# Output and down projections in parts of 3/4 and 1/4 of the columns, and two query projections moved into the forgetting group's attention

### What does this kernel compute?

```python
h = rmsnorm(x, norm1_g[l])
qa, ka, va, qb, kb, vb, qc, kc, vc, qd, kd, vd, fd = jnp.split(h @ w_in[l], offsets, axis=-1)
o_a = dilated_mixture(to_heads(qa, H_A), to_heads(ka, H_A), to_heads(va, H_A), table_a)
o_b = moba_attn(to_heads(qb, H_B), to_heads(kb, H_B), to_heads(vb, H_B), table_b)
...
o_d = forgetting_attn(to_heads(qd, H_D), to_heads(kd, H_D), to_heads(vd, H_D), log_f)
mix = jnp.concatenate([from_heads(o_a), from_heads(o_b), from_heads(o_c), from_heads(o_d)], axis=-1)
x = x + group_rmsnorm(mix, mix_norm_g[l]) @ w_out[l]
h = rmsnorm(x, norm2_g[l])
x = x + (jax.nn.silu(h @ w_gate[l]) * (h @ w_up[l])) @ w_down[l]
return rmsnorm(x, final_g)
```

### What was edited?

- y and z are summed in parts of 384 and 128 columns (`Y_PARTS`) instead of 256 and 256. Output pieces 4 to 7 all do their first part before any does its second; the same holds for the last four down pieces, where before it was the last two.
- The query projections of groups C and A move from behind the key projections of group B to between the exponentials and the value products of group D.
- Two of the eight squares of x move from ScalarE to VectorE.
- y, the gated rows and the folded squares are turned by pairs of 64-column matmuls instead of one of 128 columns (`turn_halves`). The last chunk's turn of the gated rows comes two gate/up pieces later.

```diff
+Y_PARTS = (slice(0, 3 * HALF // 2), slice(3 * HALF // 2, 2 * HALF))
+LOW_TILES = 2 * Y_PARTS[0].stop // P
+LAST_DOWN = 4
+VECTOR_SQUARES = 2
@@ plan()
-    for half in range(2):
-        split(2 + half)
-        for k in range(half * NK // 2, (half + 1) * NK // 2):
-            step("square_x", k)
+    for k in range(VECTOR_SQUARES):
+        step("square_x", k)
+    split(2)
+    for k in range(VECTOR_SQUARES, NK // 2):
+        step("square_x", k)
+    split(3)
+    for k in range(NK // 2, NK):
+        step("square_x", k)
@@
     exp(1)
+    project_q(GROUP_C)
     project_v(GROUP_A, (0,))
     turn(0)
     turn(1)
+    turn_q(GROUP_C)
+    project_q(GROUP_A)
     project_v(GROUP_A, (1,))
     values(0)
+    turn_q(GROUP_A)
     project_v(GROUP_A, (2,))
@@
     project_k(GROUP_B, 1)
-    project_q(GROUP_C)
     project_v(GROUP_B, (0,))
-    turn_q(GROUP_C)
-    project_q(GROUP_A)
     scores(GROUP_C)
     exp(2)
     exp(3)
-    turn_q(GROUP_A)
@@
-    out(4, 0, 1)
-    out(5, 0, 1)
-    for n in (6, 7):
+    for n in (4, 5, 6, 7):
         out(n, 0)
     step("keep_y", 0)
-    out(6, 1)
+    for n in (4, 5, 6):
+        out(n, 1)
     step("turn_y", 0)
     out(7, 1)
@@
-            if c >= 1 and i == 1:
+            if c >= 1 and i == (1 if gu_width(c) == GU else 3):
                 step("turn_gu", c - 1)
@@
-    for f in range(FC - 2):
+    for f in range(FC - LAST_DOWN):
@@
-        for f in range(FC - 2, FC):
+        for f in range(FC - LAST_DOWN, FC):
             step("down", f, half)
@@ vector
+                elif e[0] == "square_x" and e[1] < VECTOR_SQUARES:
+                    k = e[1]
+                    dve.tensor_tensor(squares[k], x_raw[k], x_raw[k], ALU.mult).then_inc(squared, 1)
@@
-                    if half == 0:
-                        dve.wait_ge(z_added, 1)
+                    if half == 1:
+                        cols = half_cols(0)
+                        dve.wait_ge(z_added, 2)
@@ tensor
+            def turn_halves(bank, rows):
+                for side in range(2):
+                    mm = pe.matmul(bank[side_rows(side)], rows[:, side_rows(side)], ident, start=True, stop=True)
+                return mm
@@
-                    p, cols = PIECE_AT["down", f, 0], half_cols(half)
+                    p, cols = PIECE_AT["down", f, 0], Y_PARTS[half]
```

More of the change, by code:

```diff
@@ L570, in hybrid_layer @@
         x_own_turned = h2
-        unread_z = [mix[:, 0:HALF], mix[:, HALF:]]
+        unread_z = [mix[:, cols] for cols in Y_PARTS]
         with ExitStack() as first:
@@ L748, in half_cols, with y_width @@
             return slice(half * HALF, (half + 1) * HALF)
+        def y_width(half):
+            return Y_PARTS[half].stop - Y_PARTS[half].start
         def gate_bank(c):
@@ L765, in y_bank @@
         def y_bank(half):
-            return ps[:, SCORE + half, 0:HALF]
+            return ps[:, SCORE + half, 0:y_width(half)]
         def turned_y_bank(half):
-            return ps[:, TURN + half, 0:HALF]
+            return ps[:, TURN + half, 0:y_width(half)]
         def y_done(half):
@@ L953, in _ @@
                     act.activation(h[:, :, k, 0, :], by_tiles(x_raw[k]), ACT.Copy, scale=vector("norm1", k)).then_inc(x_hi, 1)
-                elif e[0] == "square_x":
+                elif e[0] == "square_x" and e[1] >= VECTOR_SQUARES:
                     k = e[1]
@@ L1043, in _ @@
                     act.wait_ge(y_turned, 1)
-                    for i in range(NK // 2):
+                    for i in range(LOW_TILES):
                         act.activation(h2[:, i, :], turned_y_bank(0)[:, i * OWN:(i + 1) * OWN], ACT.Copy,
@@ L1049, in _ @@
                     for half in range(2):
-                        act.activation(unread_z[half], y[:, half_cols(half)], ACT.Square,
+                        act.activation(unread_z[half], y[:, Y_PARTS[half]], ACT.Square,
                                        accum_out=y_squares[:, half:half + 1]).then_inc(y_squared, 1)
@@ L1061, in _ @@
                     act.wait_ge(z_added, half + 1)
-                    act.activation(unread_z[half], z_sum[:, half_cols(half)], ACT.Square,
+                    act.activation(unread_z[half], z_sum[:, Y_PARTS[half]], ACT.Square,
                                    accum_out=z_squares[:, half:half + 1]).then_inc(z_squared, 1)
@@ L1173, in _ @@
                     half = e[1]
-                    cols = half_cols(half)
+                    cols = Y_PARTS[half]
                     dve.wait_ge(x_rows_landed, 32)
@@ L1178, in _ @@
                 elif e == ("turn_y", 1):
-                    gain = vec[:, VECTOR_AT["norm2"]:VECTOR_AT["norm2"] + NK].rearrange("p (h j) -> p j h", h=2)[:, HALF // P:, :]
+                    gain = vec[:, VECTOR_AT["norm2"]:VECTOR_AT["norm2"] + NK].rearrange("p (h j) -> p j h", h=2)[:, LOW_TILES // 2:, :]
                     dve.wait_ge(y_turned, 2)
-                    dve.tensor_tensor(h2[:, NK // 2:, :].rearrange("p (j h) t -> p j h t", h=2),
+                    dve.tensor_tensor(h2[:, LOW_TILES:, :].rearrange("p (j h) t -> p j h t", h=2),
                                       turned_y_bank(1).rearrange("p (j h t) -> p j h t", h=2, t=OWN),
-                                      gain.unsqueeze(3).broadcast_to([P, HALF // P, 2, OWN]), ALU.mult).then_inc(y_scaled_high, 1)
+                                      gain.unsqueeze(3).broadcast_to([P, y_width(1) // P, 2, OWN]), ALU.mult).then_inc(y_scaled_high, 1)
                 elif e[0] == "norm_y":
@@ L1202, in _ @@
                     half = e[1]
-                    cols = half_cols(half)
                     dve.wait_ge(*z_done(half))
-                    dve.tensor_tensor(z_sum[:, cols], y_bank(half), y[:, cols], ALU.add).then_inc(z_added, 1)
-                    if half == 0:
-                        dve.wait_ge(z_added, 1)
+                    dve.tensor_tensor(z_sum[:, Y_PARTS[half]], y_bank(half), y[:, Y_PARTS[half]], ALU.add).then_inc(z_added, 1)
+                    if half == 1:
+                        cols = half_cols(0)
+                        dve.wait_ge(z_added, 2)
                         dve.wait_ge(gain_landed, 32)
@@ L1407, in _ @@
                     _, n, half = e
-                    p, cols = PIECE_AT["out", n, 0], half_cols(half)
+                    p, cols = PIECE_AT["out", n, 0], Y_PARTS[half]
                     wait_landed(pe, p)
@@ L1423, in _ @@
                     pe.wait_ge(turned_kept, PAIRS)
-                    for b in range(HALF // P):
+                    for b in range(y_width(half) // P):
                         block = slice(b * P, (b + 1) * P)
-                        mm = pe.transpose(turned_y_bank(half)[:, block], y[:, half_cols(half)][:, block], ident)
+                        mm = turn_halves(turned_y_bank(half)[:, block], y[:, Y_PARTS[half]][:, block])
                     mm.then_inc(y_turned, 1)
@@ L1431, in _ @@
                     for half in range(2):
-                        mm = pe.matmul(ps[:, VALUE, 0:1], fold, y_squares[:, half:half + 1], start=half == 0, stop=half == 1)
+                        for side in range(2):
+                            mm = pe.matmul(ps[side_rows(side), VALUE, 0:1], fold[:, side_rows(side)], y_squares[:, half:half + 1],
+                                           start=half == 0, stop=half == 1)
                     mm.then_inc(y_folded, 1)
@@ L1439, in _ @@
                     if c == 0:
-                        pe.wait_ge(*((y_scaled_low, i + 1) if i < NK // 2 else (y_scaled_high, 1)))
+                        pe.wait_ge(*((y_scaled_low, i + 1) if i < LOW_TILES else (y_scaled_high, 1)))
                     wait_landed(pe, p)
@@ L1451, in _ @@
                         block = slice(b * P, (b + 1) * P)
-                        mm = pe.transpose(ps[:, TURN + c % 2, block], gu_rows[c % 2][:, block], ident)
+                        mm = turn_halves(ps[:, TURN + c % 2, block], gu_rows[c % 2][:, block])
                     mm.then_inc(gu_turned, 1)
```

### Where does the old version spend its time?

One profiled execution on the slowest core, in us unless ns is written; L12 is line 12 of the kernel. 1 busy time (PEld: TensorE's weight loads), 2 busy tenths in 40 slices (PEclk: granted clock), 3 DMA queues, 4 the chain that ended last, 5 costly groups with the idle time before them and its releaser, 6 DMA issues.

```text
span 193.3 us, 3362 instructions; the slowest of 8 cores (189.5 to 193.3 us)
## 1 busy us (share of the span) xinstructions
PE 183.6 (95%) x1337; PEld 123.1 (64%) x1337; DVE 53.5 (28%) x111; ACT 62.1 (32%) x132; POOL 41.7 (22%) x62
## 2 busy tenths in 40 slices
PE   7999999999999999999999999999999999999960
PEld 3367659999886998779879875433333334666430
DVE  0276422266987003310341400111011011100021
ACT  2475950369026534101346663312000000000021
POOL 3000043999999820100001011010000000000001
PEclk9999999999999999999999999999999999999996
DMA  4999999999999991756999999999999999999802
GB/s 61 211 352 273 339 360 318 332 299 307 338 337 319 345 328 41 224 210 188 276 331 306 319 356 332 317 341 360 314 293 326 291 309 343 337 348 318 305 12 54
DMA packets 18232, 54.94 MB, mean 284 GB/s; under 512 B 2796, under 2 KB 3728, under 8 KB 18216
## 3 DMA queue, kind: packets, MB, share of 16 engines
q1 hardware_dynamic: 16744, 53.18, 85.4%
q0 software_dynamic: 848, 0.86, 1.7%
q10 hardware_dynamic: 624, 0.67, 1.3%
HBM read 54.42 MB, written 0.29 MB: 283 GB/s over the span
## 4 chain that ended last, share of the span: by engine, by line
PE 53%; issue 31%; DMA 5%; SPq 4%; ACT 2%; DVE 1%; POOL 1%; POOLq 0%; DVEq 0%; ACTq 0%
PE ps L1231 12%; PE ps L1233 10%; PE ps L1232 10%; PE ps L1238 9%; DMA raw<-in_weights 5%; SPq L841 2%; PE ps L1388 2%; PE ps L1360 2%; PE ps L1375 2%; SPq L838 2%; ACT w_hi L942 1%; ACT bias L956 1%; PE ps L1271 1%; PE ps L1403 1%; DVE w_lo L809 1%
## 5 line engine op out<-in xcount | busy, mean ns | idle before, releaser
L1239 PE MATMUL ps<-raw,h 128*64 128x128 f32 (+2 forms) x120 | 30.7, 400 | 0.0
L1238 PE MATMUL ps<-raw,h 128*64 128x128 f32 (+2 forms) x120 | 30.7, 400 | 0.0
L1231 PE MATMUL ps<-w_hi,h 128*128 128x256 f32 (+1 forms) x96 | 28.3, 295 | 0.6 <-DVE w_lo L809 0.6
L1232 PE MATMUL ps<-w_lo,h 128*128 128x256 f32 (+1 forms) x96 | 27.0, 282 | 0.0
L1233 PE MATMUL ps<-w_hi,h 128*128 128x256 f32 (+1 forms) x96 | 27.0, 281 | 0.0
L809 DVE TENSOR_TENSOR w_lo<-raw,w_hi 128x1024 fp32r<-128x1024 f32 (+1 forms) x12 | 15.8, 1332 | 24.2 <-ACT w_hi L942 24.2
L1238 PEld LDWEIGHTS ps<-raw,h 128*64 128x64 f32 x120 | 14.1, 137 | 12.4 <-issue 11.1
L1231 PEld LDWEIGHTS ps<-w_hi,h 128*128 128x128 f32 x96 | 18.1, 189 | 2.5 <-issue 1.4
L1232 PEld LDWEIGHTS ps<-w_lo,h 128*128 128x128 f32 x96 | 18.1, 189 | 0.0
L1233 PEld LDWEIGHTS ps<-w_hi,h 128*128 128x128 f32 x96 | 18.1, 189 | 0.0
L1231 PE MATMUL ps<-h,w_hi 128*128 128x512 f32 (+1 forms) x48 | 17.6, 366 | 0.0
(11 more groups left out here) (171 smaller groups left out, 348.8 us busy)
## 6 DMA issues: line engine op xcount, KB each, us to landing
raw<-in_weights SPq DMA_DIRECT2D x53, 512.0 KB, 18.4
tile_slots<-in_weights SPq DMA_DIRECT2D x16, 512.0 KB, 14.7
split_slots<-in_weights SPq DMA_DIRECT2D x15, 512.0 KB, 13.1
raw<-in_weights SPq DMA_DIRECT2D x9, 256.0 KB, 14.8
raw<-in_x_turned SPq DMA_DIRECT2D x8, 256.0 KB, 8.2
raw<-in_weights SPq DMA_DIRECT2D x2, 520.0 KB, 10.0
bias<-in_weights SPq DMA_DIRECT2D x2, 512.0 KB, 13.8
vals<-in_weights SPq DMA_DIRECT2D x2, 512.0 KB, 15.0
```

The costliest lines, as they stand in the source:

```text
L1231: pe.matmul(bank, a[0], b[0], start=first, stop=False)
L1232: pe.matmul(bank, a[0], b[1], start=False, stop=False)
L1238: pe.matmul(bank[side_rows(0)], rows, low, start=start, stop=stop)
L1239: return pe.matmul(bank[side_rows(1)], rows, high, start=start, stop=stop)
```

### How long did it take before?

| | |
|---|---|
| time, median of 3 runs | 194.89 us (194.25 to 195.2) |
| profiled execution, its time | 195.05 us |
| its span on the slowest core (core 1) | 193.3 us |
| spans of the eight cores | 189.5 to 193.3 us |
| PE, DVE, ACT, POOL busy | 95%, 28%, 32%, 22% |
| read from HBM | 54.42 MB, 283 GB/s over the span |

### What was expected?

The weight stream was taken to set the end: about 3 us of idle time recovered, part lost again behind the gap, leaving 1.4 us; tail and other parts net 0. So 194.9 - 1.4 = 193.5 us, range 191.9 to 195.0.

### Did it help?

The kernel needs nearly the same time, 0.36% less.

| | kernel before | changed kernel |
|---|---|---|
| time, median of 20 runs each | 194.72 us | 193.97 us |
| ratio, 95% interval | | 0.9964 (0.9947 to 0.9982) |
| profiled execution, its time | 195.05 us | 194.09 us |
| its span on the slowest core | 193.3 us (core 1) | 192.3 us (core 5) |
| time in a second comparison, run with the experiments, median | 197.22 us | 195.62 us |

The kernel is faster in both, by 0.7 us and by 1.6 to 1.8 us. The experiments ran in two batches on two chips, and the kernel before was timed in each: 196.98 us in the first batch (the queries alone, the queries back, one more query moved, one slot less), 197.22 us in the second (the other four, the changed kernel among them).

What follows compares the result with a forecast made beforehand.

Steps and rivals of the forecast that it cites:

- The stream sets the end: At the end, TensorE waits for the last down piece, starting at 185.58 us; earlier TensorE savings only lengthen that wait.
- 3 us of idle time recovered in the gap: Where the weight stream runs dry, 9.6 us idle: four slots freed earlier recover about 3 us.
- The slip of the values and keys behind the moved queries: Values of A and keys of B, supplying the rest of the gap, come about 3.5 us later.
- the rival in which the delayed keys and values move the gap instead of filling it: At the gap: nothing recovered, TensorE's end slightly longer, 195.2 us; chance of slower 0.08.
- Part of it is lost again behind the gap: Around 95 to 112 us, the stream ahead waits for slots freed in unchanged order; 1.4 of 3 us remain.
- The moved squares add nothing: Squares of x moved from ScalarE to VectorE: granted in full, they add nothing to the gain.
- Tail, net 0: Behind the last down piece: about 0.2 us more TensorE work, shorter last add and square, longer square before; net 0.
- 896 and 768 columns: TensorE's columns after the last piece, 896 changed instead of 768 before, taken as about 0.2 us more.

Runs made afterwards that it cites:

- the queries back: Changed kernel with the query projections of groups C and A back behind group B's keys, the rest kept; 0.9966 of the kernel before, 196.46 us.

### Why was the prediction right in sign and range, and where it missed?

**Main cause.** Before and after were timed twice: 194.72 and 193.97 us in the first comparison, 197.22 and 195.62 us in the second, beside part of the experiments. The experiments ran in two batches, and each ratio below is against the kernel before in its own batch. The kernel is faster because the stream of weights, on which the slowest cores wait at the end, is idle for less time, and the largest part of that is the query projections of groups C and A. Done inside group D's attention they free four weight slots before the stream runs dry. With the moved queries alone the kernel took 0.9928 (0.9891 to 0.9965) of the time of the kernel before; adding them to the parts of 384 and 128 columns took the ratio from 0.9988 to 0.9933, 1.04 us in medians (196.97 to 195.93). A second, smaller part are the two squares of x on VectorE: alone they gave 0.9961 (0.9931 to 0.9991); on top of the rest 0.9933 became 0.9911, 0.31 us, which the two intervals (0.9904 to 0.9962 and 0.988 to 0.9941) don't tell from nothing. The parts of 384 and 128 columns with the halved turns gave 0.9988 (0.9959 to 1.0017), not told from nothing either. The moved queries also shorten TensorE's own way a little: from the first exponentials to the root of y's mean, behind the output projection, it takes 67.2 us with the queries alone moved, against 67.6 in the kernel before, means of the cores. How much of the gain comes by that way was not separated.

**The stream sets the end: right for the slowest cores, by a small margin.** On the slowest core the matmuls of the last down piece waited for its landing in both kernels and started at 185.58 us before and 184.62 after; the profiled span fell by 1.0 us, from 193.3 to 192.3. With one weight slot less, 20 instead of 21 in `raw`, and TensorE's work unchanged, the changed kernel took 1.0006 of the kernel before; the changed kernel itself took 0.9964 and 0.9911 in its two comparisons, so the slot cost 0.8 to 1.9 us, where a piece of 512 KB takes 1.6 us at 320 GB/s. The prediction did not ask how long TensorE waits, though. From 120 us on its idle time in front of weight pieces was 1.0 us on the slowest core before, 0.4 in the mean of the cores, and none on three of the eight. A stream that gains much more than that hands the end to TensorE.

**3 us of idle time recovered in the gap: under-sized.** The prediction read core 1, whose stream was idle for 9.6 us between 70 and 90 us; after the change it was idle for 2.9 us there, 6.7 less. In the mean of the eight cores the idle time from 72 to 90 us fell from 7.4 to 3.4 us, and at 90 us the changed kernel had moved 1.23 MB a core more, 3.8 us of stream at 325 GB/s. The slip of the values and keys behind the moved queries was put at 3.5 us; on core 1 the four loads after the gap were issued 4.6 us later. In those microseconds the stream's idle time came back: from 90 to 102 us it rose from 0.2 to 2.5 us in the mean. So the rival in which the delayed keys and values move the gap instead of filling it was true for a part of it.

**Part of it is lost again behind the gap: right, but under-sized by about half.** The prediction took 1.6 of 3 us as lost between 95 and 112 us. In moved bytes the lead went from 1.23 MB a core at 90 us to 0.26 MB at 120 us: 3.8 us of stream shrank to 0.8, so 3.0 us were lost. From 100.6 us on SyncE issued its loads at the same times in both kernels (core 1), since each waits for TensorE to be done with a slot, and that order is unchanged there; a stream that is ahead only has fewer loads waiting (5.0 us from issue to landing instead of 9.6, for four pieces issued between 88 and 100 us). The price of moving work ahead of the slots showed when group B's query was moved too: 0.25 MB more than the changed kernel at 96 us, 0.61 MB less at 120 us, and 1.0026 (1.0002 to 1.0051) of the kernel before. That query cost 1.7 us in its new place and gave back 1.0 in the old one (core 0), where it had filled a wait of TensorE.

**The moved squares add nothing: wrong.** The prediction gave them nothing, since what TensorE saves early would only lengthen its wait at the end. Moved alone they took 0.9961 (0.9931 to 0.9991) of the time of the kernel before. On some cores TensorE waited 0.2 to 1.0 us for the low part of a value weight between 20 and 30 us, because ScalarE made four squares ahead of its high part; with the early squares this wait was there on one core of 48. It is more than 160 us ahead of the end, but it delays everything that TensorE frees, and the stream's hole begins only at 72 us, so an earlier TensorE frees the slots of the hole earlier. That this is the way of the gain is argued, not shown. In the mean of the cores the wait is 0.1 to 0.3 us, less than the 0.8 to 0.9 us gained. The first exponentials of group D start at 61.0 to 61.7 us in the six kernels with early squares and at 61.1, 61.6, 62.1 and 62.1 in the four without, the 61.1 being the kernel before of the first comparison; two of these four, in the same batch and with the same code up to that point, differ by 0.5 us.

**Tail, net 0: right.** From the start of the last piece's matmuls to the mean of the squares of z it is 3.00 us before and 2.98 after. TensorE needs 0.23 us longer up to the last add (1.79 us instead of 1.56), as forecast; what follows is 0.25 us shorter, since the last add and square have 128 columns (0.29 and 0.31 us instead of 0.42 each). The prediction's 896 and 768 columns are half of what the trace has, as each piece holds two blocks of rows (1792 and 1536); its 0.2 us are those of the full count.

**The sum.** Forecast was a gain of 1.4 us, to 193.5. The first comparison gave 0.7 us (ratio 0.9964, 0.9947 to 0.9982), the second 1.6 to 1.8 (0.9911, 0.988 to 0.9941), and these intervals don't meet. That the forecast lies between them is in part luck: the gap gave more than it assumed, the way behind the gap took more back, and the squares, which it left out, gained. In bytes what was left at 120 us in the first comparison is 0.8 us, against the 1.4 forecast, and 0.7 us is what was measured. Why the two comparisons differ was not tried. What the traces show is a slower stream in all eight kernels of the two batches, 20.6 to 20.9 MB a core by 72 us where both kernels of the first comparison had moved 21.5. There TensorE waits longer for weights near the end (1.7 to 3.0 us from 120 us on in seven of them, 0.7 with the queries alone, against 0.4 in the kernel before of the first comparison), so a stream that is ahead has more to gain. It also outruns the slots less: the lead left at 120 us was 0.64 MB instead of 0.26 (the changed kernel against the one with the parts alone).

### What carries over to other kernels?

Where a prefetched stream sets the end and runs dry once, look for buffers that can come free before that point: here four slots freed earlier were worth 1.0 to 1.5 us. Count slots on both sides of the hole: of a lead of 3.8 us, 0.8 were left 30 us later, because behind the hole the slots came free as before. Work moved ahead of them delays them by its own length unless it fills a wait: one query more made the kernel slower than before. Ask how long the compute engine really waits at the end, 1.0 us here on the slowest core, since a faster stream can gain little more than that. Read the idle time on all cores, since the slowest core's is not the mean.

### What did the runs show of the hardware?

A core's stream can be faster while its neighbour's is idle. Changed kernel, 88 to 90 us, core 2 and then core 3:

```profile
88.00:90.00 2.00, 2.00 (x14) 1.78 (x14) 0.69 (x1) 0.00 (x0) 0.00 (x0) 1.00 0.09 37
```

```profile
88.00:90.00 2.00, 2.00 (x10) 1.60 (x9) 0.00 (x0) 0.00 (x0) 0.00 (x0) 1.00 0.96 381
```

Core 3 moved 381 GB/s beside a neighbour at 37; over 126 to 132 us, with both at full share, core 3 moved 348 and core 2 356. Over all ten profiled kernels, in windows of 2 us from 60 to 180 us, a core at a share of 0.9 to 1.1 moved 345 GB/s on average in the 22 windows in which the neighbour (0 and 1, 2 and 3, and so on) had a share under 0.3, and 322 where it had over 0.9. With other cores taken as the neighbour the first figure is 300 to 329, on 5 to 13 windows each. The Trainium skill's page "HBM Reference", section "Specifications (TRN2)", says that two cores of a pair share the bandwidth of their HBM, about 358 GB/s each, and that a core streaming alone measures more, about 425. The trace agrees in direction: 381 against some 350. So a core's idle time is not wholly lost to the chip, but no run here isolates what that is worth in time.

At a full share the rate is not constant. From 108 to 114 us the eight cores moved 348 GB/s on average before and 300 after, at shares of 1.03 and 0.97, and from 102 to 108 us 310 and 287, at 0.98 and 1.01. The share of busy DMA engines therefore overstates how much of the lead is kept, and bytes moved by a given time show it. Why the rate is lower, whether for fewer loads waiting or for another reason, was not separated.
